# Differential attention on one Trainium2 core: scores of both maps released together, q scaled beforehand, last product of v split

### What is the reference?

```python
s = einsum('bqhmd,bkhmd->bhmqk', q_i, k) * DK ** -0.5     # m: two maps, DK = 64
p = softmax(where(causal, s, -inf))
a = p[:, :, 0] - lam * p[:, :, 1]
o = einsum('bhqk,bkhd->bqhd', a, v)                       # then a norm over each head's 128
```

### What does the change do?

Every part concerns the attention units and the projection jobs around them.

- `scores` takes a unit, not a step: it waits until both exponentials of the unit before are done, writes chunk 0 of both maps, then chunk 1 of both, and signals both maps at its end.
- q is scaled by 1/8 where its jobs are emptied, on either engine (on VectorE a `tensor_scalar` in place of a copy, for k too); the exponential's scale is 1; the maximum is written negated, and the scaling of it is gone.
- The last product of v is split: its second half of the sum is done first, then the values of the unit before and the scores of the 17th unit, then its first half. A semaphore, `rows_free`, says that the second half is done; the first exponential of the 17th unit waits for that in place of the whole product, since it writes where the second half read. The job goes to bank 6.
- In the first 16 units the output block is transposed and scaled in the third unit of a block and no longer in the fourth.
- In the 15th unit VectorE empties the first two pool products before the combination.
- In the last 16 units ScalarE's exponentials stay ahead of the copies, but for the last unit's, which come behind them.

```diff
--- before.py
+++ after.py
@@ -229,6 +229,7 @@
         order_s, pool_s, lam_s = sem("order_s"), sem("pool_s"), sem("lam_s")
+        rows_free = sem("rows_free")
         pooled = sem("pooled")
@@ -271,9 +272,14 @@
+        turned_at = (HEADS - 2, HEADS - 1)
         tile_of = {"q": 0, "k": 1, "v": 2, "u": 3}
         def bank_of(n):
+            if n == len(jobs) - 1:
+                return 6
             return n % 8 if n < first_late else (1, 3)[(n - first_late) % 2]
         def user_before(n):
@@ -659,7 +665,8 @@
                     elif what in "qk":
-                        ins = act.activation(qkT[:, "qk".index(what), a, b * HALF:(b + 1) * HALF], bank, ACT.Copy)
+                        ins = act.activation(qkT[:, "qk".index(what), a, b * HALF:(b + 1) * HALF], bank, ACT.Copy,
+                                             scale=DQK ** -0.5 if what == "q" else 1.0)
                     elif what == "u":
@@ -678,12 +685,12 @@
                     if u == UNITS_A:
-                        act.wait_ge(job_done, number[rows_v[TB - 1]] + 1)
+                        act.wait_ge(rows_free, 1)
                     n = (i + 1) * P
...
                     act.activation(probs[s4][:, 0:n], ps[:, 2 * m:2 * m + 2, :].rearrange("p a b -> p (a b)")[:, 0:n],
-                                   ACT.Exp, bias=soft[:, s4, 0:1], scale=DQK ** -0.5,
+                                   ACT.Exp, bias=soft[:, s4, 0:1], scale=1.0,
                                    accum_out=soft[:, s4, 1:2]).then_inc(exped, 1)
                 def leave(u):
@@ -707,11 +714,14 @@
                             empty(number[job])
-                    elif u + 1 < len(units):
+                    elif u + 2 < len(units):
                         exps(2 * u + 2)
...
                     leave(u)
-                    if h == HEADS - 1 and i >= 1:
+                    if u + 2 == len(units):
+                        exps(2 * u + 2)
+                        exps(2 * u + 3)
+                    if h == turned_at[u >= UNITS_A] and i >= 1:
                         mix(i - 1)
@@ -867,7 +877,8 @@
                     elif what in "qk":
-                        ins = dve.tensor_copy(qkT[:, "qk".index(what), a, b * HALF:(b + 1) * HALF], bank)
+                        ins = dve.tensor_scalar(qkT[:, "qk".index(what), a, b * HALF:(b + 1) * HALF], bank,
+                                                DQK ** -0.5 if what == "q" else 1.0, None, ALU.mult)
                     elif what == "u":
@@ -914,9 +925,7 @@
                     o.need()
-                    o.did(dve.reduce_max(soft[:, 4 + s4, 0:1], sc[:, 0:n], axis=AX))
-                    o.need()
-                    dve.tensor_scalar(soft[:, s4, 0:1], soft[:, 4 + s4, 0:1], -DQK ** -0.5, None, ALU.mult).then_inc(biased, 1)
+                    dve.reduce_max(soft[:, s4, 0:1], sc[:, 0:n], axis=AX, negate=True).then_inc(biased, 1)
                 def combine(u):
@@ -946,9 +955,12 @@
                 for u, (i, h) in enumerate(units):
+                    ahead = slots_a[u][:2] if u < UNITS_A and slots_a[u][0][0] == "pool" else []
+                    for job in ahead:
+                        empty(number[job])
                     combine(u)
                     if u < UNITS_A:
-                        for job in slots_a[u]:
+                        for job in slots_a[u][len(ahead):]:
                             empty(number[job])
@@ -1331,10 +1343,11 @@
-                def product(n, ks):
+                def product(n, ks, first=0, last=None):
                     what, a, b, _ = jobs[n]
-                    if 0 in ks:
+                    last = pieces(n) - 1 if last is None else last
+                    if first in ks:
                         if what in tile_of and (a, b) == (0, 0):
@@ -1349,7 +1362,7 @@
                         elif what == "v":
-                            ins = pe.matmul(bank, hT[:, k, a * P:(a + 1) * P], ring[:, 0, k, :], start=k == 0, stop=k == KC - 1)
+                            ins = pe.matmul(bank, hT[:, k, a * P:(a + 1) * P], ring[:, 0, k, :], start=k == first, stop=k == last)
                         elif what == "pool":
@@ -1357,8 +1370,9 @@
                                             hT[:, k, b * HALF:(b + 1) * HALF], start=k == 0, stop=k == KC - 1)
-                    if ks[-1] == pieces(n) - 1:
+                    if last in ks:
                         ins.then_inc(job_done, 1)
+                    return ins
                 def pieces(n):
@@ -1371,17 +1385,18 @@
-                def scores(step):
-                    u, m = divmod(step, 2)
+                def scores(u):
                     i, h = units[u]
-                    if step >= 2:
-                        pe.wait_ge(exped, step - 1)
-                    part = slice(m * DQK, (m + 1) * DQK)
+                    if u:
+                        pe.wait_ge(exped, 2 * u)
                     for c in range(0, (i + 1) * P, HALF):
                         w = min(HALF, (i + 1) * P - c)
-                        ins = pe.matmul(ps[:, 2 * m + c // HALF, 0:w], qkT[part, 0, h, i * P:(i + 1) * P],
-                                        qkT[part, 1, h, c:c + w], start=True, stop=True)
-                    ins.then_inc(scored, 1)
+                        for m in range(2):
+                            part = slice(m * DQK, (m + 1) * DQK)
+                            ins = pe.matmul(ps[:, 2 * m + c // HALF, 0:w], qkT[part, 0, h, i * P:(i + 1) * P],
+                                            qkT[part, 1, h, c:c + w], start=True, stop=True)
+                    ins.then_inc(scored, 2)
                 def turn_out(i):
@@ -1406,6 +1421,8 @@
                     pe.wait_ge(turn_ev, turns[u + 1])
+                    if u == UNITS_A:
+                        all_empty(len(jobs))
                     if h == 0 and i >= 2:
@@ -1416,7 +1433,6 @@
                 scores(0)
-                scores(1)
                 for u, (i, h) in enumerate(units):
@@ -1424,36 +1440,46 @@
+                        final = u + 1 == UNITS_A
+                        lo, hi = range(KC // 2), range(KC // 2, KC)
                         for n in whole:
-                            product(n, range(KC // 2))
+                            if final:
+                                pe.wait_ge(mixed, TB // 2 - 1)
+                                product(n, hi, KC // 2, KC // 2 - 1).then_inc(rows_free, 1)
+                            else:
+                                product(n, lo)
                         for n in ahead[:2]:
...
                             values(u - 1)
+                        if final:
+                            all_empty(len(jobs) - 1)
+                            scores(u + 1)
                         for n in whole:
-                            product(n, range(KC // 2, KC))
+                            if final:
+                                product(n, lo, KC // 2, KC // 2 - 1)
+                            else:
+                                product(n, hi)
                         for n in ahead[2:]:
...
                     elif u + 1 < len(units):
-                        scores(2 * u + 2)
-                        scores(2 * u + 3)
+                        scores(u + 1)
                     if u + 1 == len(units):
...
                     turn(u)
-                    if h == HEADS - 1 and i >= 1:
+                    if h == turned_at[u >= UNITS_A] and i >= 1:
                         turn_out(i - 1)
...
                         product(n, range(1))
-                    if u + 1 == UNITS_A:
-                        all_empty(len(jobs))
-                    scores(2 * u + 2)
-                    scores(2 * u + 3)
+                    if not final:
+                        scores(u + 1)
                 def product_out(b, n, ks):
```

### What does the profiler show before the change?

One profiled execution on the slowest core, in us unless ns is written; L12 is line 12 of the kernel. 1 busy time (PEld: TensorE's weight loads), 2 busy tenths in 40 slices (PEclk: granted clock), 3 DMA queues, 4 the chain that ended last, 5 costly groups with the idle time before them and its releaser, 6 DMA issues.

```text
span 2124.7 us, 32062 instructions
## 1 busy us (share of the span) xinstructions
PE 2051.0 (97%) x13417; PEld 1671.4 (79%) x13418; DVE 668.6 (31%) x1452; ACT 292.6 (14%) x470; POOL 230.7 (11%) x378
## 2 busy tenths in 40 slices
PE   5999989999799999999999999999999999999997
PEld 3444446555799889789887899988897888989997
DVE  3004567444323222222222223222222222222214
ACT  2001235311101101000101011111010010010103
POOL 0001223311200000000100010001000010010102
PEclk9999989999799999999999999999999999999998
DMA  5110020311687988997999888899999998887855
GB/s 218 40 40 0 0 80 1 129 70 60 240 302 267 326 292 288 318 317 257 318 329 337 306 290 281 272 316 324 318 316 321 323 321 300 288 294 264 282 180 198
DMA packets 231448, 500.61 MB, mean 236 GB/s; under 512 B 7782, under 2 KB 8319, under 8 KB 231314
## 3 DMA queue, kind: packets, MB, share of 16 engines
q1 hardware_dynamic: 216626, 453.93, 59.3%
q0 software_dynamic: 12256, 43.73, 8.3%
q10 hardware_dynamic: 2432, 1.07, 0.2%
HBM read 463.63 MB, written 35.13 MB: 235 GB/s over the span
## 4 chain that ended last, share of the span: by engine, by line
PE 72%; DVE 1%; issue 0%; DMA 0%; ACT 0%; POOL 0%; ACTq 0%; DVEq 0%; POOLq 0%
PE ps L1546 57%; PE ps L1573 12%; PE ps L1560 2%; PE ps L1566 1%; PE ps L1553 1%; DMA hT<-h_rows,hT 0%; DVE x L1145 0%; DVE xn L1112 0%; ACT hT L753 0%; DVE hT L1252 0%; ACT x L805 0%; DVE x L1242 0%; DVE qk L1256 0%; POOL out L595 0%; DVE hT L1138 0%
## 5 line engine op out<-in xcount | busy, mean ns | idle before, releaser
L1546 PE MATMUL ps<-hT,qk 128*128 128x128 f32 (+6 forms) x4096 | 504.8, 284 | 6.3 <-DVE x L1145 2.9
L1546 PEld LDWEIGHTS ps<-hT,qk 128*128 128x128 f32 x4096 | 496.6, 192 | 16.0 <-issue 15.5
L1573 PE MATMUL ps<-w_ring,hT 128*128 128x512 f32 x576 | 251.8, 593 | 0.0
L1546 PE MATMUL ps<-hT,v 128*128 128x128 f32 (+6 forms) x2048 | 249.2, 282 | 0.0
L1546 PE MATMUL ps<-hT,u_all 128*128 128x128 f32 (+6 forms) x2048 | 249.2, 282 | 0.0
L1546 PEld LDWEIGHTS ps<-hT,u_all 128*128 128x128 f32 x2048 | 246.1, 191 | 0.0
L1546 PEld LDWEIGHTS ps<-hT,v 128*128 128x128 f32 x2048 | 246.1, 191 | 0.0
L1546 PE MATMUL ps<-hT,w_ring 128*128 128x136 f32 (+5 forms) x1792 | 236.7, 293 | 1.4 <-issue 0.7
L1546 PEld LDWEIGHTS ps<-hT,w_ring 128*128 128x128 f32 x1792 | 232.1, 190 | 3.7 <-issue 3.1
L1573 PEld LDWEIGHTS ps<-w_ring,hT 128*128 128x128 f32 x576 | 107.5, 190 | 126.7 <-issue 126.3
L757 ACT ACTIVATE hT<-hT 128x768 f32<-128x768 f32 x64 | 53.8, 840 | 861.4 <-DVE hT L1126 861.4
(11 more groups left out here) (232 smaller groups left out, 1480.2 us busy)
## 6 DMA issues: line engine op xcount, KB each, us to landing
w_ring<-in_w_down SPq DMA_DIRECT2D x64, 2048.0 KB, 7.9
qk<-in_w_gate SPq DMA_DIRECT2D x32, 2048.0 KB, 8.2
qk<-in_w_up SPq DMA_DIRECT2D x32, 2048.0 KB, 10.4
v<-in_w_gate SPq DMA_DIRECT2D x32, 2048.0 KB, 10.5
u_all<-in_w_up SPq DMA_DIRECT2D x32, 2048.0 KB, 8.7
x<-in_b_down SPq DMA_DIRECT2D x32, 512.0 KB, 11.3
w_ring<-in_w_in SPq DMA_DIRECT2D x4, 2048.0 KB, 15.7
x<-in_x SPq DMA_DIRECT2D x8, 512.0 KB, 13.1
```

What stands on the lines that cost most here:

```text
L1546: ins = pe.matmul(bank[:, m, 0:n], w[g][:, k, m * P:(m + 1) * P], rhs[:, k, 0:n], start=k == 0, stop=k == KC - 1)
L1573: ins = pe.matmul(ps[:, 2 * (g % PAIRS), :], aT[:, k, 0:P], w[g][:, k, :], start=k == 0, stop=k == KC - 1)
```

### What were the times without the change?

| | us |
|---|---|
| median of 3 runs | 2126.11 |
| the profiled execution, its own time | 2126.55 |
| its span, first to last instruction | 2124.70 |
| PE busy in the span | 2051.0 |
| DVE, ACT, POOL busy | 668.6, 292.6, 230.7 |

### What did the forecast say?

TensorE's chain of waits was taken as the bound, attention's losses passing on to the end. Gains 3.4 + 0.5 + 1.2 + 3.2 = 8.3 us gave 2118.0 us, range 2112.5 to 2125 (the forecast's own 2115 to 2121).

### What happened to the run time?

Change in run time: -0.6%.

The changed kernel takes 2112.34 us in the median of 4 runs (2111.72 to 2113.12), the kernel before 2125.93 beside it (2123.16 to 2126.43): a ratio of 0.994, 95% interval 0.9927 to 0.9952. It is 13.6 us faster. The profiled execution took 2112.84 (span 2111.0, where before had 2124.7).

What follows compares the result with a forecast made beforehand.

Steps and rivals of the forecast that it cites:

- (b): Passage to the last 16 units: scores inside the split product of v hide bias and maximum; 0.5 us gain, 0 to 1.1.
- (c): Loop of the last 16 units: two scalings fewer, less later masks and clock falls; 1.2 us gain, bounds -14 to +3.5.
- (a): 15th unit: emptying pool products before the combination closes TensorE's hole, scores start sooner; 3.4 us gain, bounds 2.4 to 4.
- (d): End of attention: copies before the last exponentials let values run right behind the last ones; 3.2 us gain, bounds 2 to 3.5.
- Removed: Last 16 units: two scalings gone take 0.36 us off each of 13 whole periods.
- Added: Last 16 units: scores wait for the second exponential, costing 0.2 us on average in ten periods without an output block.
- The clock: Last 16 units: TensorE's rests may drop it to 1.2 GHz; 1.5 us allowed for the whole loop.
- The pairing: Last 16 units: alternating the two maps' score chunks gains nothing, as the row halves overlapped without it.
- Edits that cost nothing: q and k evictions, SP's loads, first 16 units' scores and POOL's queue: under 1 us even where evictions are uncovered.
- Some rests cost the clock: Rival, last 16 units: four falls, one per row block at the output unit, cost 6.4 us; time 2123; chance 0.16.
- The clock stays down: Slower rival, last 16 units: TensorE at 1.2 GHz in about every unit, loop -14.3 us; time 2133; chance 0.10.
- No fall at all: More-gain rival: without clock falls in passage and loop, the sum is 10.4 to 11.2 us; time about 2115; chance 0.14.

Runs made afterwards that it cites:

- the fillers: Ten transposes of the identity, unused, added to the changed kernel in TensorE's wait before the 18th unit's scores; 2109.0 us, ratio 0.992.
- map by map: Changed kernel with each map's scores released by its own exponential and signalled on their own, as before the change; 2109.84 us, ratio 0.9927.

### Why was the prediction right, and where it was wrong?

**Direction and mechanism** were right: the gain comes before the projection, most of it in the four places named, and is passed on whole. Of the 13.7 us between the two spans, the terms of the sum held 10.1, and 8.3 were forecast. The 5.4 that the forecast lacked are 0.93 in the first units, 0.71 in (b), 1.31 between the 18th and the 19th mask, 0.78 in (c), 0.33 in (a) and (d), and 1.34 ahead of attention and behind it.

**(a) The 15th unit:** 3.51 us against 3.4. Right, step by step: the order alone gave 3.6 in this stretch. But with the scaling alone it was 2.0 already, so beside it the new order adds some 1.5. And the size was in part luck: about 1.6 of it is the fall of the clock in the one execution that was profiled, and the kernel with only the end changed had the same hole without that fall.

**(b) The passage:** 1.21 us against 0.5, and above its upper bound of 1.1. The step that failed is "TensorE sits about 3 us there" and comes back at 1.2 GHz, so that both maps take 2.5: it sat 2.29, and the clock fell only while the scores ran, which took 1.64 us. The 18th mask to the 19th gained 1.31 more, and that was in no term: (b) ended at the 18th unit and (c) counted 13 whole periods from the 19th on. The slow stretch is shorter there: the granted clock was down from 305 to 311 us before and from 300 to 303 with the change.

**(c) The loop:** 1.98 us against 1.2, with errors that partly cancel. *Removed*, 13 x 0.36: the scaling alone gave 4.75, close to that (the parts written out for the new 3.06 add up to 3.10, but 3.06 was measured). *Added*, 10 x 0.2 = 2.0: the joint release cost 74.06 - 70.82 = 3.24. Per unit it is 0.3 to 0.4 in the widest ones, as forecast, but also in the narrowest, where "about 0" was said: there the mask waits too. The units with an output block lose nothing, as forecast. In the waits of the changed kernel from 300 to 390 us (total, number, longest) nine masks stand behind the scores. One is the 18th unit's (0.30), ahead of the loop; the other eight hold 2.1 of those 3.2 us:

```profile
DVE ps L926 <- PE ps L1397: 2.4, 9, 0.4
```

*The clock*, 1.5: 0.3 paid. The only fall, at 308 to 310, lies in the loop's first unit, which takes 4.88 us, and 4.58 with the fillers, where the clock stays up. After 311 us there is none. The pairing, priced at nothing, is worth nothing.

**(d) The end:** 3.42 us against 3.2, with the values right behind each other and the last combination as the next wait. As with (a), the scaling alone brought 2.0 there.

**Edits that cost nothing** was wrong for the first units, with a gain and not a loss: "the score matrices have one chunk per map, so their order does not change" is true, but they also lose the scaling, and where TensorE's transposes wait for the combination (in three of these units) it comes back. It measured 0.93 us here, 0.95 with the scaling alone, and 1.0 the other way when the scaling was put back.

So part of what the forecast lacked is that the scaling was priced in the loop only; it stood on the path in the first units, at the 15th unit and at the end as well. In the latter two the clock did not fall behind the hole that was 0.37 us shorter. That these 0.37 us decided it is not shown, since the full hole of the 15th unit was once without a fall too.

**The rivals.** *Some rests cost the clock*: one in the change (1.70 us, in the loop's first unit), for 0.3 us and not four times 1.6; with the scaling left in it happens once too, for 1.6. *The clock stays down*: fell. From 311 us on TensorE rested 1.2 to 1.8 us in twelve units and stayed at 2.4 GHz. What the Trainium skill tells under the heading behind that rival ("TensorE: Matmul & The Clock Gate", "HAM oscillation") is of a kernel that waits some 3 to 5 us for transfers each time; the prediction carried it over to shorter rests. *No fall at all*: nearest in time (2115) and nearly right for the loop, though two falls remained around the passage; that fillers there gain 1.44 us up to the projection shows what they cost.

Left open: 0.86 us behind the projection lies within what executions differ by, and so does the 0.48 before the first product of q. The waits of the experts have no releaser in the profile, so why twenty instructions shift them was not settled. Nor was what decides whether the clock falls behind a rest.

### What carries over to other kernels?

A short instruction in a loop between two engines is to be priced at every place where that loop or a wait behind it sets the time, not only in the stretch where one looked first; here 0.15 us and its latency was worth 9 to 10 us, some of it by the clock. Release work piece by piece if the next engine can begin with a piece: one signal for both maps cost 3.2 us in 13 units of the profile, and 2.5 in the time. Two parts that shorten the same hole don't add up, so test each alone and together. And one profile is one execution: what it shows of the clock is to be compared with the traces of other kernels that have the same code there.

### What was not expected of the hardware?

- The length of a rest does not tell whether TensorE's clock falls behind it. In the 15th unit, rests of 2.44 and 2.45 us (the kernel before, only the split) were followed by 0.50, one of 2.45 (only the end) was not. In one loop 1.85 was followed by it, and 1.99, 2.11 and 2.15 were not. Shorter ones, 1.70 with the change and 1.51 map by map (297.56 us), were.
- The same kernel gets a different mean clock from execution to execution. Of the 21 of the kernel before beside the first group, eight took 2123.0 to 2123.9 us at a mean of 0.987 or 0.988, and ten 2126.2 to 2128.5 at 0.984 to 0.986.
- Products on the two row halves overlap in either written order: 1.99 us for eight passes of 1024 columns in both orders.
- Twenty instructions ahead of the experts go with 4 us less in waits that lie hundreds of us later (16.5 to 12.1 and 12.5; transposes at 297 and 536 us, the longest wait at 988), with or without an effect on attention.
